# In the 16-head attention, the values' products ahead of the turns of the probabilities

### Which function is being tuned?

```python
s = jnp.einsum('bgrqd,bgnd->bgrqn', qb, k_cmp)
p_cmp = masked_softmax(s, cmp_end[None, :] <= t[:, None])
o_cmp = jnp.einsum('bgrqn,bgnd->bgrqd', p_cmp, v_cmp)
...
s = jnp.einsum('bgrqd,bgqkd->bgrqk', qb, ks)
p = masked_softmax(s, (key_pos <= t[:, None])[:, :, None])
o_slc = jnp.einsum('bgrqk,bgqkd->bgrqd', p, vs)
...
s = jnp.einsum('bgrqd,bgkd->bgrqk', qb, kw)
p = masked_softmax(s, wmask)
o_win = jnp.einsum('bgrqk,bgkd->bgrqd', p, vw)
o = gb[..., 0:1] * o_cmp + gb[..., 1:2] * o_slc + gb[..., 2:3] * o_win
```

### What was edited?

In each step of TensorE's program the compressed values' products and the values' products of unit d-2 stand directly behind the scores of unit d+1, ahead of the turns of unit d-1 and of the turn of the compressed probabilities. What the other engines do, and in what order, is the same, and so are all semaphores and their counts.

```diff
             for d in range(NSA_PAIRS + 2):
                 if d + 1 < NSA_PAIRS:
                     nsa_pair_scores(pe, d + 1)
+                if d == 5:
+                    compressed_values(0)
+                if d >= 2:
+                    values(d - 2)
+                    if d >= 5 and (d - 2) % 3 == 1:
+                        compressed_values((d - 2) // 3)
                 if 1 <= d <= NSA_PAIRS:
                     if d == 1:
                         pe.wait_ge(cmp_built, BUILT_CV)
                     turns(d - 1)
                 if d in (3, 4):
                     compressed_turn(d - 3)
-                if d == 5:
-                    compressed_values(0)
-                if d >= 2:
-                    values(d - 2)
-                    if d >= 5 and (d - 2) % 3 == 1:
-                        compressed_values((d - 2) // 3)
```

### What does the profiler show before the change?

How to read it: one execution, slowest core, us unless ns; L and a number is a source line. 1 busy time by engine, 2 the same in 40 slices (tenths; PEclk the granted TensorE clock), 3 DMA queues, 4 the chain that set the end, 5 groups by cost and what they waited for, 6 DMA issues and landing times.

```text
span 1466.6 us, 18791 instructions
## 1 busy us (share of the span) xinstructions
PE 1393.2 (95%) x7342; PEld 1156.3 (79%) x7342; DVE 1127.0 (77%) x1351; ACT 932.6 (64%) x1104; POOL 72.7 (5%) x78
## 2 busy tenths in 40 slices
PE   7999998999999799999899999979999998799998
PEld 5877886788888677667788888857787887699986
DVE  4775678999999876587999999976566457577872
ACT  4454546989899633484788898954645664356561
POOL 0000000000000000000000000000673000000000
PEclk9999998999999999799999999989999999899999
DMA  9544554999999844403599999966444434455540
GB/s 341 191 144 145 199 174 169 376 377 395 383 396 400 312 154 149 143 2 115 215 404 368 388 385 400 397 225 203 160 151 149 161 122 144 137 194 177 198 166 35
DMA packets 128477, 342.65 MB, mean 234 GB/s; under 512 B 10188, under 2 KB 17020, under 8 KB 111868
## 3 DMA queue, kind: packets, MB, share of 16 engines
q1 hardware_dynamic: 121632, 331.57, 62.3%
q10 hardware_dynamic: 6748, 9.77, 2.0%
HBM read 340.27 MB, written 1.05 MB: 233 GB/s over the span
## 4 chain that ended last, share of the span: by engine, by line
PE 78%; DVE 11%; ACT 5%; DMA 3%; issue 2%; ACTq 1%; DVEq 0%
PE PS L655 22%; PE PS L1286 18%; PE PS L502 9%; PE PS L580 6%; PE PS L558 4%; DVE wlo L467 4%; ACT whi L461 3%; PE PS L1325 3%; PE PS L1275 2%; PE PS L1363 2%; DMA raw<-in_moe_w_down 1%; DMA raw<-in_moe_w_gate 1%; PE PS L1359 1%; PE PS L639 1%; PE PS L2021 1%
## 5 line engine op out<-in xcount | busy, mean ns | idle before, releaser
L467 DVE TENSOR_TENSOR wlo<-raw,whi 128x2048 fp32r<-128x2048 f32 x314 | 707.1, 2276 | 128.1 <-ACT whi L461 122.1
L461 ACT ACTIVATE whi<-raw 128x2048 fp32r<-128x2048 f32 x314 | 589.1, 1897 | 43.9 <-PE PS L558 17.3
L1286 PE MATMUL PS<-whi,xg 128*128 128x512 f32 x512 | 205.6, 402 | 0.0
L1286 PE MATMUL PS<-wlo,xg 128*128 128x512 f32 x512 | 200.5, 392 | 0.0
L655 PE MATMUL PS<-whi,th 128*128 128x512 f32 (+1 forms) x496 | 198.7, 401 | 1.1 <-DVE wlo L467 1.1
L655 PE MATMUL PS<-whi,tl 128*128 128x512 f32 (+1 forms) x496 | 195.6, 394 | 0.0
L655 PE MATMUL PS<-wlo,th 128*128 128x512 f32 (+1 forms) x496 | 194.5, 392 | 0.0
L655 PEld LDWEIGHTS PS<-whi,th 128*128 128x128 f32 x496 | 94.4, 190 | 24.5 <-issue 3.2
L655 PEld LDWEIGHTS PS<-whi,tl 128*128 128x128 f32 x496 | 94.3, 190 | 21.7
L1286 PEld LDWEIGHTS PS<-whi,xg 128*128 128x128 f32 x512 | 96.4, 188 | 18.6
L1286 PEld LDWEIGHTS PS<-wlo,xg 128*128 128x128 f32 x512 | 96.3, 188 | 18.6
(11 more groups left out here) (396 smaller groups left out, 2268.6 us busy)
## 6 DMA issues: line engine op xcount, KB each, us to landing
raw<-in_moe_w_gate SPq DMA_DIRECT2D x64, 1024.0 KB, 7.5
raw<-in_moe_w_up SPq DMA_DIRECT2D x64, 1024.0 KB, 8.3
raw<-in_moe_w_down SPq DMA_DIRECT2D x64, 1024.0 KB, 7.6
raw<-in_w_in SPq DMA_DIRECT2D x32, 1024.0 KB, 5.3
raw<-in_ret_w_in SPq DMA_DIRECT2D x24, 1024.0 KB, 5.2
raw<-in_w_up SPq DMA_DIRECT2D x20, 1024.0 KB, 5.2
raw<-in_w_down SPq DMA_DIRECT2D x10, 1024.0 KB, 5.0
raw<-in_ret_w_out SPq DMA_DIRECT2D x8, 1024.0 KB, 5.0
```

What stands on the lines that cost most here:

```text
L461: nc.scalar.activation(s.whi[:, high, 0:kc, 0:wide], s.raw[:, slot, 0:kc, 0:wide], ACT.Copy).then_inc(s.hi_done, 1)
L467: nc.vector.tensor_tensor(s.wlo[:, slot, 0:kc, 0:wide], s.raw[:, slot, 0:kc, 0:wide], s.whi[:, high, 0:kc, 0:wide], ALU.subtract).then_inc ...
L1286: last = nc.tensor.matmul(PS[:, bank, :], stationary(c), w[:, q, c, :], start=(start and c == 0 and k == 0), stop=(stop and c == KC - 1 an ...
```

### How fast was the old version?

| | us |
|---|---|
| time, median of 3 runs (lowest to highest) | 1468.33 (1464.84 to 1471.16) |
| the profiled execution's own time | 1468.34 |
| its span in the profile | 1466.6 |
| TensorE matmul busy, whole span | 1393.2 (95%) |
| VectorE busy, whole span | 1127.0 (77%) |
| ScalarE busy, whole span | 932.6 (64%) |
| 613 to 662 us (the attention's steps): TensorE busy | 45.07 of 49.00 |
| the same stretch: VectorE busy | 39.92 |
| the same stretch: ScalarE busy | 39.23 |

### What was expected?

TensorE, nearly full in the attention stage, was taken as the path, later VectorE. -1.0 + 1.0 + 2.1 + 1.5, less about 1 us overlap, gave some 2.6 us over 1468.33: 1471 us, 1466 to 1475.5 in 8 cases of 10.

### What happened to the run time?

Run time stayed within half a per cent, up by 0.29%.

The changed kernel takes 1472.47 us (median of 15 runs, 1467.67 to 1477.65) against 1468.54 us (15 runs, 1464.84 to 1471.16): 3.93 us longer, ratio 1.0029 with a 95% interval of 1.0017 to 1.0041. It is slower, by less than the 0.5% bound.

What follows compares the result with a forecast made beforehand.

Steps and rivals of the forecast that it cites:

- a gain at the start: Values' products of the pair before fill TensorE's 0.90 and 0.35 us waits for scaled probabilities; about 1.0 us comes off.
- the tail: At the end, with no scores left between turns and values, TensorE waits twice for ScalarE's copies: 1.5 us estimated.
- an overlap: About 1 us of the predicted waits coincide and are taken off the sum.
- the order inside a step: In the attention stage, where TensorE is nearly full, it was said to cost nothing by itself.
- the first late result: VectorE waits longer for a group's result, idle from 0.87 towards 3 us, which eats the 1.0 us gained.
- the second late result: VectorE is already the path when it waits for the next group's result; turns after it come about 2.1 us later.
- The way to the other side: VectorE far enough ahead absorbs the results' later arrival and all waits for scaled probabilities go; time ends near 1465 us.

### Why was the prediction right, and where its sizes were off?

The main cause: in the steps in which a group's result is taken, and in the last steps, the moved products hold back the turns, and the engines behind the turns work in order. With the old order put back in steps 6, 9, 10, 11 and 12 alone, the attention stage (from VectorE's first maxima to the first product of the output projection) fell from 52.95 to 49.04 us (48.92 before the change) and the kernel's ratio to the one before from 1.0029 to 1.0006 (0.9992 to 1.0020). Moving no product at all, but letting VectorE take two results one step later, already took 1.56 us off the stage, so VectorE's waiting in order is a cause in itself.

The forecast was a sum of a gain at the start, two late results and the tail, less an overlap:

- That the kernel gets some 2.6 us longer and ends at 1471 us: right in direction and about right in size. The measured median is 1472.47 us, 3.93 us above the kernel before.
- That 1.0 us comes off at the start, because products fill TensorE's wait for scaled probabilities: right, 1.03 us. The wait was not filled to the end, 0.53 and 0.36 us of it stayed.
- That the order inside a step costs nothing by itself where TensorE is nearly full: wrong, and put at nothing in the sum. A step that waits for nothing took 3.55 us from scores to scores in place of 3.39. From the scores of unit 5 to those of unit 7, two steps without a wait in either trace, the lead of 1.03 us shrank to 0.72 (22.18 us after the first maxima before, 21.46 after).
- That the first late result eats this 1.0 us: right in mechanism. VectorE's wait before it grew from 0.87 to 3.13 us (about 3 was said), and the stage went from 1.03 us ahead to 0.52 us behind, 1.55 us. The 0.5 us more fits TensorE's longer steps, about 0.15 us each.
- That the second late result costs 2.1 us: measured 2.42 us up to the turns of unit 10, of which 2.10 us are the products now ahead of the turns of unit 8 (1.02 and 1.08 us); the rest is again TensorE's longer steps.
- That the tail costs 1.5 us in two waits for ScalarE's copies, and that about 1 us of all these waits would overlap and come off the sum. There were three such waits. The first, 0.69 us, cost nothing, since the turns behind it still waited for VectorE (0.17 us). The other two, 1.27 and 0.74 us, are 2.0 us on the path. Of these about 1.0 us came off, because the products of unit 9 (1.02 us), which stood behind those turns before, had run while VectorE was late. Net the tail took 1.09 us.
- That all of it adds up to 2.6 us: too small by 1.4 us. Measured, and net of overlaps, it is -1.03 + 1.55 + 2.42 + 1.09 = 4.03 us; four stretches that follow each other add up to the whole by themselves, so the sum proves no term. Against the forecast's terms of -1.0, 1.0, 2.1 and 1.5 - 1.0 (the overlap set against the tail, where the trace shows one), the two late results were 0.9 us dearer and the tail 0.6 us. That the measured median still lies near 1471 us is no proof of these sizes.
- The way to the other side, in which VectorE is so far ahead that the late results are absorbed, did not happen: the exponentials of unit 6 were done at 636.56 us, and VectorE began with them only at 640.50, after the result, having stood idle for 3.13 us. The Trainium skill, in "DVE: scalar operands, raw-bit mode, write accounting and state across instructions", section "Flops that outlive an instruction", says that VectorE's queue is one in-order queue; this trace agrees, with work that was ready for 3.94 us behind an instruction that waited.

TensorE's dearer turns as the main cause are ruled out: with two of twelve turns moved back (steps 6 and 9) the stage lost 2.29 us, where two times 0.15 us would be 0.3 us. As a smaller part they stand; why a turn costs more behind the products than behind the scores was not tested.

One thing was left untested that bears on the remedy. Both late results had their products ready long before, the first at 633.02 us and the second at 641.42, and ScalarE, in its order, made the copies that wait for the late turns first. Taken ahead of the copies, right after the exponentials (636.56 us), the first result could begin about 2.7 us earlier than at 639.25; this is an estimate from these rows, and no run shows it.

### What carries over to other kernels?

When a wait on one engine is to be filled with other work, look at what the delayed instruction releases: here a 1.0 us gap was filled, and in later steps the turns that were pushed back held up a copy, the result behind the copy, and then VectorE, which in its program's order did nothing else until the result came. Fill gaps only in the steps that have them: with the new order in steps 2 to 5 alone the stage took 48.62 us against 48.92, and that gain is too small to show in the kernel's time (ratio 0.9993, 0.9982 to 1.0004). A pipeline's last steps may need an order of their own, since no scores are left there to run while another engine works: with steps 6 and 9 back already, putting back steps 10, 11 and 12 took another 1.62 us off the stage.

### What did the runs show of the hardware?

With the old order back in steps 11 and 12 alone, TensorE waited 1.54 and 0.34 us between turns in the tail, and its granted clock then stood at 0.50 from 659.40 to 662.00 us, the lower of its two levels (1.2 GHz of 2.4): products that took 1.09 us elsewhere took 1.98 us. In the 4.40 us ahead of that TensorE had been busy for 2.01 us, almost all of it turns. The profiled execution of the changed kernel kept 1.00 through its own waits of 0.69, 1.27 and 0.74 us, and so did the one with the old order back in steps 6 and 9 alone, through 0.74, 1.66 and 0.74 us; there TensorE was busy for 2.12 of the 4.40 us ahead of 659.70, some of it products. So these traces show the fall and its price, about 1.5 us, and not what set it off.

The changed kernel's times spread over 10 us (1467.67 to 1477.65) where the kernel before spreads over 6 (1464.84 to 1471.16). They tend to go with the mean granted clock of the whole execution, 0.968 to 0.972 in the five longest and 0.972 to 0.976 in the five shortest; where in the kernel the lower clock stood in the long ones is not shown.
